# Attention scores of a streaming encoder: 64-row products on two halves of the array, the shared rotary rows on four quarters, the mask as a one-row product

## What was changed

The 96 rows of a score are split. The 64 own rows of the keys lie on partitions 0 to 63 for even key tiles and 64 to 127 for odd ones, the queries lie on both halves, and a unit's products on the two halves go to different banks. The 32 rotary rows of the keys are stored once for all heads, spread by key tile over two quarters of the partitions (up to eight key tiles) or over four (from nine on), with the queries' rotary rows copied to all four quarters; their products add to the same banks. The mask is a product of one row that adds -1e30 to 64 columns. From nine key tiles on every unit uses all four banks, up to eight it uses two. A unit's products wait once for the exponentials of all banks that the unit uses, and the semaphore `scored` moves once, with the unit's last product. The maximum and the exponential read the banks as one strided access, with a second piece where the key tiles do not divide by the number of banks. All query loads go through SyncE's queue, and `qR` has one buffer. In the last stage of the projection that loads the first keys ahead, the destinations follow the new layout.

```diff
+def plain_keys(K):
+
+    return K["big"][:, 0:1024 * H].rearrange("p (h t n) -> p h t n", h=H, n=P)
+
+
+def load_plain_keys(sp, sc, K, g, loaded):
+
+    for b in range(4):
+        t = 4 * g + b
+        sp.dma_start(plain_keys(K)[64 * (b % 2):64 * (b % 2) + DN, :, t // 2, :],
+                     sc["kT"][0:DN, :, t * P:(t + 1) * P]).then_inc(loaded, 16)
...
+        kR = sb("kR", [P, 4, P])
+        qR = sb("qR", [P, H, P])
+        hide = sb("hide", [P, P + 64])
         new_kT = sb("new_kT", [DQ, H, DEC])
         v = sb("v", [P, NT + 1, H * DV])
-        q = [sb(f"q{u}", [MASKED, H, P]) for u in range(2)]
+        q = [sb(f"q{u}", [P, H, P]) for u in range(2)]
...
-        chunks = {t: -(-tiles[t] // 4) for t in order}
-        pieces = {t: 2 if chunks[t] > 2 else 1 for t in order}
+        lanes = {t: 2 if tiles[t] <= 8 else 4 for t in order}
+        full = {t: tiles[t] // lanes[t] for t in order}
+        pieces = {t: 2 if t == TS or full[t] and tiles[t] % lanes[t] else 1 for t in order}
...
-        piece_no, group_no, parts_no, banks, before_bank = {}, {}, {}, {}, {}
-        last_in, n_part, nxt = [0] * 4, 0, 0
+        piece_no, group_no, parts_no, banks, before, spots = {}, {}, {}, {}, {}, {}
+        last_in, n_part, nxt = {}, 0, 0
         for s in range(N):
             t = units[s][0]
-            m = chunks[t]
-            if m in (2, 4) and nxt % 2:
-                nxt = (nxt + 1) % 4
-            if m == 1 and nxt == 3:
-                nxt = 0
-            mine = [(nxt + c) % 4 for c in range(m)]
-            nxt = (nxt + m) % 4
-            split = [mine] if pieces[t] == 1 else [mine[:2], mine[2:]] if mine[0] < 3 else [mine[:1], mine[1:]]
+            if t == TS:
+                mine = [(nxt + c) % 4 for c in range(3)]
+                nxt = (nxt + 3) % 4
+                split = [mine[:2], mine[2:]] if mine[0] < 3 else [mine[:1], mine[1:]]
+            else:
+                mine = (0, 1, 2, 3) if lanes[t] == 4 else ((0, 1), (0, 2), (1, 2))[s % 3] if 14 <= s < 4 * H else ((0, 1), (2, 3))[s % 2]
+                spots[s] = mine
+                split = [mine] if full[t] else []
+                split += [mine[0:tiles[t] % lanes[t]]] if tiles[t] % lanes[t] else []
...
+            before[s] = max(last_in.get(b, 0) for b in mine[0:tiles[t]])
...
+        def piece(s, i):
+
             t = units[s][0]
-            c0 = 512 * sum(len(banks[s, x]) for x in range(i))
-            return c0, min(c0 + 512 * len(banks[s, i]), keys[t]), 512 * banks[s, i][0]
+            if t == TS:
+                c0, c1, o = span(s, i)
+                return ps[:, o:o + c1 - c0], prob[s % 3][:, c0:c1]
+            m, F, some = lanes[t], full[t], banks[s, i]
+            bank_ = ps4[:, some[0]:some[-1] + 1:max(some[-1] - some[0], 1) if len(some) == 2 else 1, :]
+            if F and i == 0:
+                return bank_[:, :, 0:F * P], prob[s % 3][:, 0:m * F * P].rearrange("p (b n) -> p b n", b=m)
+            r = len(some)
+            return bank_[:, :, F * P:(F + 1) * P], prob[s % 3][:, m * F * P:(m * F + r) * P].rearrange("p (b n) -> p b n", n=P)
...
+            for half in range(2):
+                eng.dma_start(q[k % 2][64 * half:64 * half + DN, :, :], sc["qT"][0:DN, :, t * P:(t + 1) * P]).then_inc(q_in[k % 2], 16)
+
+        def load_qR(eng, t, c):
+
+            for b in range(4):
+                eng.dma_start(qR[32 * b:32 * b + DR, 4 * c:4 * c + 4, :], sc["qT"][DN:DQ, 4 * c:4 * c + 4, t * P:(t + 1) * P]).then_inc(qR_in[c], 16)
...
+            def next_q(k):
+
+                if k < len(order):
+                    if k >= 2:
+                        sp.wait_ge(scored, all_exp(last_unit[order[k - 2]]))
+                    load_q(sp, k)
+
+            def next_qR(p, c):
+
+                if p < NT:
+                    if p >= 1:
+                        sp.wait_ge(scored, all_exp(first_unit[p - 1] + 4 * c + 3))
+                    load_qR(sp, p, c)
+
+            next_q(0)
+            next_qR(0, 0)
+            for b in range(2):
+                load_rope(2, b, 4, rope_in[0])
+            next_qR(0, 1)
...
+            for p in range(5, NT):
+                next_qR(p, 0)
+                next_qR(p, 1)
+                next_q(p + 2)
+                if p == 8:
+                    for b in range(2):
+                        load_rope(4, b, 4, rope_in[1])
...
+            nc.gpsimd.memset(hide[:, 0:64], 1.0).then_inc(hide_set, 1)
+            nc.gpsimd.memset(hide[:, 64:P], 0.0).then_inc(hide_set, 1)
+            nc.gpsimd.memset(hide[:, P:], -1e30).then_inc(hide_set, 1)
...
+                if before[s]:
+                    pe.wait_ge(expd, before[s])
...
-                            continue
-
-                        e = b - P if b == keys[t] else b
-                        if e > a:
-                            mm = nc.tensor.matmul(ps[:, o:o + e - a], q[k % 2][0:DQ, h, :], keys_of(DQ, h, a, e), start=True, stop=True)
-                        if b > e:
-                            mm = nc.tensor.matmul(ps[:, o + e - a:o + b - a], q[k % 2][:, h, :], keys_of(MASKED, h, e, b), start=True, stop=True)
-                    mm.then_inc(scored, 1)
+                                                      past_keys(hs[u], PAST + a, PAST + b), start=True, stop=True)
+                        mm.then_inc(scored, 1)
+                    return
+                m = lanes[t]
+                some = [b for b in range(m) if b < tiles[t]]
+                count = {b: (tiles[t] - b + m - 1) // m for b in some}
+                for b in some:
+                    half = slice(64 * (b % 2), 64 * (b % 2) + DN)
+                    where = kN[half, h, b // 2:b // 2 + (m // 2) * (count[b] - 1) + 1:m // 2, :]
+                    nc.tensor.matmul(ps4[:, spots[s][b], 0:count[b] * P], q[k % 2][half, h, :], where, start=True, stop=False)
+                b = t % m
+                r, edge = 32 * QUAD[b], count[b] * P
+                nc.tensor.matmul(ps4[:, spots[s][b], edge - 64:edge], hide[r:r + 1, 0:P], hide[r:r + 1, P:], start=False, stop=False)
+                if h % 4 == 0:
+                    pe.wait_ge(qR_in[h // 4], 64 * (t + 1))
+                if s == 0:
+                    pe.wait_ge(rope_in[0], 32)
+                if t == 8 and h == 0:
+                    pe.wait_ge(rope_in[1], 64)
+                for b in sorted(some, key=lambda b: QUAD[b] % 2):
+                    rows_ = slice(32 * QUAD[b], 32 * QUAD[b] + DR)
+                    mm = nc.tensor.matmul(ps4[:, spots[s][b], 0:count[b] * P], qR[rows_, h, :], kR[rows_, 0:count[b], :],
+                                          start=False, stop=True)
+                mm.then_inc(scored, pieces[t])
...
-                        c0, c1, o = span(s, i)
+                        src, dst = piece(s, i)
                         h = hs[0] // len(hs)
-                        nc.scalar.activation(prob[s % 3][:, c0:c1], ps[:, o:o + c1 - c0], ACT.Exp,
+                        nc.scalar.activation(dst, src, ACT.Exp,
                                              bias=negmax[:, s % 4:s % 4 + 1],
                                              accum_out=sums[at(t) % 3][:, h, i:i + 1]).then_inc(expd, 1)
-                    if s == last_unit[t] and at(t) + 2 < len(order):
-                        act.wait_ge(scored, all_exp(s))
-                        load_q(act, at(t) + 2)
...
-                        c0, c1, o = span(s, i)
+                        src, _ = piece(s, i)
+                        axis = AXX if len(src.shape) == 2 else AXXY
                         if pieces[t] == 1:
-                            nc.vector.tensor_reduce(negmax[:, u4:u4 + 1], ps[:, o:o + c1 - c0], AXX, ALU.max,
-                                                    negate=True).then_inc(row_max, 1)
+                            nc.vector.tensor_reduce(negmax[:, u4:u4 + 1], src, axis, ALU.max, negate=True).then_inc(row_max, 1)
                         else:
-                            nc.vector.tensor_reduce(part[:, u4, i:i + 1], ps[:, o:o + c1 - c0], AXX,
-                                                    ALU.max).then_inc(part_max, 1)
...
```

More of the change, by code:

```diff
@@ L23 @@
 AXX = mybir.AxisListType.X
+AXXY = mybir.AxisListType.XY
+QUAD = (0, 2, 1, 3)
 P = 128
@@ L382, in load_wkv, with past_group @@
                          w[k * P:(k + 1) * P, :, c0:c0 + DN]).then_inc(loaded, 16)
-def key_group(K, g):
-    return K["big"][:, g * 512 * H:(g + 1) * 512 * H].rearrange("p (h n) -> p h n", n=512)
+def past_group(K, g):
+    at = (2 + g) * 512 * H
+    return K["big"][:, at:at + 512 * H].rearrange("p (h n) -> p h n", n=512)
+def plain_keys(K):
[5 more added lines that the diff above has]
+                     sc["kT"][0:DN, :, t * P:(t + 1) * P]).then_inc(loaded, 16)
 def project_a(nc, io, sc, K):
@@ L504, in store @@
                     for g in range(2):
-                        sp.dma_start(key_group(K, g)[0:DQ, :, :], sc["kT"][:, :, g * 512:(g + 1) * 512]).then_inc(next_keys_in, 16)
```

(114 more changed lines are left out.)

2 lines of the change are left out of this document (1 added, 1 removed).

## The program it belongs to

```python
def block_attend(q, k, v, qpos, kpos):
    s = jnp.einsum('bqhd,bkhd->bhqk', q, k).astype(jnp.float32) * (q.shape[-1] ** -0.5)
    mask = (kpos // CHUNK)[None, :] <= (qpos // CHUNK)[:, None]
    p = jax.nn.softmax(jnp.where(mask, s, -jnp.inf), axis=-1).astype(v.dtype)
    return jnp.einsum('bhqk,bkhd->bqhd', p, v)
# in the mixer: k = concat(own 64 rows of each head, broadcast of the 32 rotary rows)
```

## Where the time went without the edit

| what | value |
|---|---|
| time, median of 3 (lowest to highest) | 3552.37 us (3551.09 to 3552.77) |
| profiled execution: time / span | 3551.16 us / 3549.6 us |
| mean granted TensorE clock (share of 2.4 GHz) | 0.969 |
| PE busy | 3367.1 us, 95% of the span |
| DVE busy / ACT busy | 1839.7 us, 52% / 1114.0 us, 31% |
| scores with 96 rows, L1099, PE | 236.5 us in 576 instructions |
| scores with 97 rows, L1101, PE | 54.7 us in 256 instructions |
| transposes of the probabilities, L1112, PE | 164.1 us in 1124 instructions |
| values, L1133, PE | 154.9 us in 2320 instructions |

### Its profile

How to read it: one execution, slowest core, us unless ns; L and a number is a source line. 1 busy time by engine, 2 the same in 40 slices (tenths; PEclk the granted TensorE clock), 3 DMA queues, 4 the chain that set the end, 5 groups by cost and what they waited for, 6 DMA issues and landing times. The chain is left out here.

```text
span 3549.6 us, 49528 instructions
## 1 busy us (share of the span) xinstructions
PE 3367.1 (95%) x18689; PEld 2323.6 (65%) x18689; DVE 1839.7 (52%) x2970; ACT 1114.0 (31%) x3015; POOL 696.9 (20%) x567
## 2 busy tenths in 40 slices
PE   6999999999989999989998899999999989799998
PEld 3555555555556777765554688887788879666665
DVE  3122222222235555545554785866858648577674
ACT  1121211212125555431110352543623355122221
POOL 0000000000020000000000554544444411333341
PEclk9999999999979999998999899999999998899999
DMA  8521212212164100005331454544445468765662
GB/s 286 186 73 57 80 58 77 76 56 74 46 170 107 50 22 22 18 13 193 110 116 49 125 152 124 147 128 125 130 130 165 123 188 215 210 181 156 172 180 62
DMA packets 422191, 412.61 MB, mean 116 GB/s; under 512 B 133300, under 2 KB 356960, under 8 KB 419808
## 3 DMA queue, kind: packets, MB, share of 16 engines
q1 hardware_dynamic: 374888, 366.78, 35.5%
q10 hardware_dynamic: 40232, 19.55, 2.2%
q0 software_dynamic: 6864, 23.47, 2.2%
HBM read 281.72 MB, written 128.01 MB: 115 GB/s over the span
## 5 line engine op out<-in xcount | busy, mean ns | idle before, releaser
L575 PE MATMUL a_bank<-k_big,a_hT 128*128 128x512 f32 x1024 | 444.9, 592 | 0.0
L2348 DVE SCALAR_TENSOR_TENSOR d_cv<-d_xb,k_wconv,d_cv 128x512 f32<-128x512 f32 (+1 forms) x288 | 386.3, 1354 | 11.6 <-ACT d_cv L2199 3.6
L575 PEld LDWEIGHTS a_bank<-k_big,a_hT 128*128 128x128 f32 x1024 | 192.1, 190 | 229.7 <-issue 229.6
L1099 PE MATMUL c_ps<-k_big,c_q 96*128 96x512 f32 (+3 forms) x576 | 236.5, 541 | 0.0
L3082 PE MATMUL r_bank<-k_w_next,r_mixT 128*128 128x512 f32 x512 | 231.9, 601 | 0.0
L1550 PE MATMUL m_bank<-m_w_out,m_mixT 128*128 128x512 f32 x512 | 223.8, 595 | 0.0
L1226 ACT ACTIVATE c_prob<-c_ps,c_negmax 128x1024 f32<-128x1024 f32 (+7 forms) x200 | 170.5, 856 | 51.4 <-DVE c_negmax L1305 33.2
L1308 DVE TENSOR_REDUCE c_part<-c_ps 128x1 f32<-128x1024 f32 (+8 forms) x136 | 129.0, 972 | 102.1 <-PE c_ps L1099 83.3
L1550 PEld LDWEIGHTS m_bank<-m_w_out,m_mixT 128*128 128x128 f32 x512 | 96.6, 191 | 115.8 <-issue 115.8
L1198 ACT ACTIVATE c_probT<-c_pst 128x512 f32<-128x512 f32 (+3 forms) x166 | 93.2, 562 | 243.5 <-PE c_pst L1112 242.9
L1112 PE MATMUL c_pst<-k_consts,c_prob 128*128 128x128 f32 x1124 | 164.1, 281 | 1.7 <-ACT c_probT L1198 1.0
(11 more groups left out here) (431 smaller groups left out, 6283.4 us busy)
## 6 DMA issues: line engine op xcount, KB each, us to landing
k_big<-in_c_w_in SPq DMA_DIRECT2D x64, 1024.0 KB, 6.0
k_n_kv<-scratch_qkv SPq DMA_DIRECT2D x17, 1024.0 KB, 5.4
scratch_qkv<-d_ts SPq DMA_DIRECT2D x64, 256.0 KB, 2.3
a_w_ada<-in_c_w_ada SPq DMA_DIRECT2D x16, 768.0 KB
l_kT<-scratch_g_kT SPq DMA_DIRECT2D x17, 512.0 KB, 5.3
l_qT<-scratch_g_qT SPq DMA_DIRECT2D x17, 512.0 KB, 6.1
k_n_kT<-scratch_g_kT SPq DMA_DIRECT2D x17, 512.0 KB, 6.0
r_qT<-scratch_g_qT SPq DMA_DIRECT2D x17, 512.0 KB, 7.7
```

Source lines behind the costliest of these rows:

```text
L575: mm = nc.tensor.matmul(o[:n, 0:w], hT[u][:, k, :n], weights[:, k, at:at + w], start=(k == 0), stop=(k == KD - 1))
L1099: mm = nc.tensor.matmul(ps[:, o:o + e - a], q[k % 2][0:DQ, h, :], keys_of(DQ, h, a, e), start=True, stop=True)
L2348: ins = nc.vector.scalar_tensor_tensor(cv[e][:, 0:w], m[:, j:j + w], K["wconv"][:, j * NB + b:j * NB + b + 1], cv[e][:, 0:w], ALU.mult, AL ...
```

## Forecast, written ahead of the run

TensorE bounds the attention before; after, the chain of scores, maximum and exponential sets long units' period. Terms of 67 to 100, 25 to 40 and 5 to 20 us were summed to about 115, giving 3667 us, range 3600 to 3735.

## On the chip

The edit cost 4.9% of the run time.

The kernel takes 3729.2 us (median of 3, 3719.34 to 3729.22) instead of 3552.37: slower by 177 us, a ratio of 1.0488 (95% interval 1.0474 to 1.0502). The profiled execution is the fastest of the three, so its span of 3717.6 us is only 168.0 more than before.

A forecast was written before the change was run, and what follows sets the result against it.

The forecast's parts named there:

- the mechanism of the long tiles: From nine key tiles on, scores, maximum and exponential run as a serial chain; 67 to 100 us more.
- its term for the short tiles: Up to eight key tiles: dearer scores and shared banks 25 to 40 us, smaller loads with one rotary-query buffer 5 to 20.
- the chain behind its scores: Unit of 14 key tiles: maximum, combining, exponential, accumulator reads and about 0.3 us of handovers take 5.0 us.
- The products gain nothing: Scores of 14 key tiles, split over halves and quarters: 2.5 to 3.1 us instead of 3.02, little saved.
- The step, two deep: TensorE: 28 value products take 1.75 us, half of one by one, so products on separate array parts overlap two deep.
- the forecast's count: Scores counted in key tiles of 0.216 us: for 14, halves cost 7, quarters 3.5 to 7, the mask 0.5.
- The forecast's three terms: Long tiles 67 to 100 us; short tiles' dearer scores and shared banks 25 to 40; loads and rotary-query buffer 5 to 20.

## Looking back

### Why the prediction was right, and where it was mis-sized

- **The outcome.** The kernel takes 177 us more by the medians; the attention takes 169 us more by the profiles: 79 us in the eight long query tiles (nine to 16 key tiles), 87 us in the eight short ones (one to eight) and 3 us in the sample. The long tiles lose their time to the one wait and the one signal (80 us when only these are put in), the short ones to dearer products and a longer time at half clock. The forecast had the direction and the mechanism of the long tiles. With 115 us it was too low, by its term for the short tiles, which are the larger part.
- **Long tiles: as forecast.** The forecast said that from nine key tiles on one set of four banks and one signal turn scores, maximum and exponential into a serial chain, for 67 to 100 us. Putting only these waits and this signal into the kernel before, with its old products, cost the same tiles 80 us (3634.2 us in all, ratio 1.023), and letting the split products wait and signal by pairs of banks took 36 of the 79 back (3690.1 us in all). This is shown by these two runs, not argued; what the other 43 us of the kernel with pairs consist of was not tested. The unit of 14 key tiles was forecast at 7.5 to 8.1 us and takes 7.58; the chain behind its scores was forecast at 5.0 us and lasts 4.60.
- **The products gain nothing, as forecast.** Scores of 14 key tiles were forecast at 2.5 to 3.1 us instead of 3.02; they take 2.98. With nine key tiles they take 0.39 us more than before, with 16 they take 0.26 less, over all units of the long tiles 4 us more. Own rows on two halves take 1.71 us of the 2.98, mask and rotary rows on quarters 1.27, a factor of 1.8 and of 2.4 against 3.02 us for the 96-row products one by one. The Trainium skill's page "TensorE: Matmul & The Clock Gate", "Measured speedup vs the span model", gives 3.07 for four products on quarters with 512 columns. The trace stays below that, with the mask's product inside its 1.27 us. One reading behind this step was off: the forecast took 28 value products for 1.75 us, but one float32 product shows as two instructions, so these are 14 products, and 1.75 us is 0.58 of the 3.02 us that 14 would take one by one. The step, two deep, still holds.
- **The term that was mis-sized: up to eight key tiles.** The forecast had 25 to 40 us for dearer products and shared banks plus 5 to 20 for loads; these tiles lost 87 us, 57 with one to four key tiles and 30 with five to eight. Two things went wrong. The price of a short product was too low: by the forecast's count, in products of 0.216 us, a unit of one key tile is one for the own rows, one for the rotary rows and half a one for the mask, 0.54 us, and a unit of eight key tiles is half a product dearer than before, 0.11 us. At full clock the first takes 1.05 us (1028.77 to 1029.82 us in the kernel after with full products put ahead; 0.22 us in the kernel before with the same addition), and the second is 0.50 us dearer (2.33 us instead of 1.83). And the forecast had nothing for the clock: tiles 0 to 3 run at half clock, and they stayed there to 1134 us instead of 1062 us. Stretches before, then after (length, busy us of PE, PEld, DVE, ACT and POOL with counts, then granted clock, DMA share and GB/s):

```profile
1021.00:1062.00 41.00, 38.99 (x168) 28.85 (x168) 14.23 (x42) 18.08 (x58) 15.69 (x23) 0.50 0.83 225
1062.00:1085.00 23.00, 22.17 (x167) 15.99 (x167) 16.57 (x41) 10.63 (x28) 2.14 (x4) 1.00 0.17 44
```

```profile
1021.00:1134.00 113.00, 108.01 (x456) 66.05 (x457) 29.83 (x91) 28.93 (x98) 3.02 (x6) 0.50 0.50 120
1134.00:1142.00 8.00, 6.82 (x55) 4.07 (x53) 4.44 (x9) 2.45 (x7) 1.07 (x2) 0.92 0.18 58
```

- **What holds tiles 0 to 3 up.** TensorE is busy 108 of the first 113 us, so it is its own work at half clock, not waiting. A unit of one key tile had one product of 0.42 us at half clock in the kernel before (1022.91 to the transpose at 1023.33); it now has three, one behind the other. The timeline of TensorE after shows the unit at 1026.31 us:

```profile
1026.31 0.79 PE L1200 MATMUL c_ps<-k_big,c_q 64*128 64x128 f32 x2
1027.03 0.68 PE L1203 MATMUL c_ps<-c_hide 1*128 1x64 f32 x2
1027.51 0.74 PE L1212 MATMUL c_ps<-c_kR,c_qR 32*128 32x128 f32 x2
1028.18 0.47 PE L1225 MATMUL c_pst<-k_consts,c_prob 128*128 128x128 f32 x1
```

These are 1.87 us of scores, and the mask, 64 columns on one row, takes 0.48 of them. Giving tiles 0 to 3 back their whole 96 rows returned 9 of the 57 us, which is hardly clear of the spread. Giving the mask back its 97th row returned 17 more, with half clock to 1082 instead of 1126 us. For the later rise of the clock alone there is only an estimate: such a unit's scores take 1.87 us at half and 1.05 us at full clock, a factor of 1.8, so the work that the kernel before did in 22 us at full clock would have taken some 40 at half, and 18 of the 57 us. The two runs leave 31 us. In the second of them 20 us are waits for shared banks and rotary queries, against 5 us in the kernel after, so how the 31 us divide among these and the clock is open. Filling the idle time ahead with full products raised the clock, but it fell again in the split products and nothing was won.
- **Tiles 4 to 7** lost 30 us, mostly at full clock, as read from the traces alone. Their scores take 0.5 to 0.8 us longer in each unit, 20 us in all (2.33 instead of 1.83 us for eight key tiles, start to start of the transposes). The rotary queries' load kept TensorE waiting once for 5.1 us at 1192 us, with the clock at 0.59 from 1196 to 1200 us.
- **What the range owed to its margin.** The forecast's three terms add up to 97 to 160 us, with 128 in the middle; it took 115. The measured 177 us lie above all three terms together, and inside the stated range, which went to 183 us more than before, only by the margin that the range had beyond them. That the range held is in part luck, since the clock, which cost time in the short tiles, was not in the forecast at all.

### What to carry to other kernels

Before a product is split over parts of the array, look at what the result feeds: here TensorE had just enough other work to hide maximum and exponential as long as banks were released one by one and signalled in two pieces, and a single signal with a single release cost the long tiles 80 us with the old products, as much as the whole change cost them (79). The Trainium skill's page "TensorE: Matmul & The Clock Gate", "The cost: per-tile semaphore tail", calls one signal on the last product safe and cheaper. The kernel before with only the single signal and the single release put in (3634.2 us instead of 3552) shows the price of both together where consumers could have begun on the first bank; the signal was not tried without the release. And a one-row product takes a place in the sequence like any other: 32 of them, in the four shortest query tiles, cost 17 us, so a mask that rides as one more row of an existing product was the cheaper one.

### What the hardware showed unexpectedly

- In the kernel with full products put ahead of the first scores, TensorE was busy 13.00 of 13 us at a granted clock of 1.00 (1019 to 1032 us) and then 16.00 of 16 us at 0.52: the clock fell with TensorE reported busy throughout, when full products gave way to short ones of 64, 32 and 1 rows.
- A product of one row and 64 columns took 0.27 us of TensorE's sequence at full clock (1029.18 to 1029.45 in that kernel), more than a product of 97 rows and 128 columns that stands alone in its unit (0.22 us, 1029.64 to 1029.86 in the kernel before with the same addition). Whether the one row costs this, or the change of rows from product to product, no run separates.
- A wait for a load was paid twice here: after 3.15 us of waiting for the rotary keys at 1297 us the granted clock was 0.51 from 1301 to 1306 us, and eight transposes took 1.97 us instead of 1.09.
